# Router logits from the unscaled residual, and two modulation pairs moved behind the experts

**Profile.** One profiled execution on the slowest core, in us unless ns is written; L12 is line 12 of the kernel. 1 busy time (PEld: TensorE's weight loads), 2 busy tenths in 40 slices (PEclk: granted clock), 3 DMA queues, 4 the chain that ended last, 5 costly groups with the idle time before them and its releaser, 6 DMA issues.

```text
span 2266.3 us, 29442 instructions
## 1 busy us (share of the span) xinstructions
PE 1894.2 (84%) x12382; PEld 1267.1 (56%) x12382; DVE 744.8 (33%) x1716; ACT 334.8 (15%) x759; POOL 0.2 (0%) x4
## 2 busy tenths in 40 slices
PE   7999999966566666666666679999999999999999
PEld 4777788512111111111111137868889978688899
DVE  3656243300000000000000025572656545625654
ACT  4122031200000000000000010260210102612100
POOL 0000000000000000000000000000000000000000
PEclk9999999987887888787878789999999999999999
DMA  9365478999999999999999995524644555246441
GB/s 327 111 249 197 173 262 321 400 427 429 429 427 429 427 429 429 427 430 427 429 428 428 430 398 173 177 75 168 241 164 164 189 192 177 85 167 232 158 168 57
DMA packets 148022, 648.82 MB, mean 286 GB/s; under 512 B 10660, under 2 KB 17425, under 8 KB 123158
## 3 DMA queue, kind: packets, MB, share of 16 engines
q1 hardware_dynamic: 144124, 643.78, 71.8%
q10 hardware_dynamic: 3802, 3.65, 0.6%
HBM read 646.36 MB, written 1.05 MB: 286 GB/s over the span
## 4 chain that ended last, share of the span: by engine, by line
PE 58%; DMA 34%; DVE 5%; ACT 2%; issue 1%; SPq 0%; ACTq 0%; DVEq 0%
DMA ring<-in_w_exp 33%; PE bank L2073 15%; PE bank L922 12%; PE bank L2756 6%; PE bank L1856 4%; PE bank L1608 4%; PE bank L2671 3%; PE bank L1871 2%; PE bank L936 1%; PE bank L965 1%; DMA ring<-in_w_in 1%; PE bank L1533 1%; DVE scr L2582 1%; PE bank L800 1%; PE bank L963 1%
## 5 line engine op out<-in xcount | busy, mean ns | idle before, releaser
L1856 PE MATMUL bank<-ring,arena 128*32 128x512 f32 x1968 | 306.9, 758 | 205.3 <-DMA ring<-in_w_exp 194.9
L1856 PEld LDWEIGHTS bank<-ring,arena 128*32 128x32 f32 x1968 | 60.9, 124 | 433.9 <-DMA ring<-in_w_exp 313.8
L922 PE MATMUL bank<-hx,ring 128*128 128x256 f32 x1344 | 295.8, 382 | 5.5 <-DMA ring<-in_w_in 4.8
L922 PEld LDWEIGHTS bank<-hx,ring 128*128 128x128 f32 x1344 | 256.4, 191 | 43.4 <-DMA ring<-in_w_in 5.2
L1871 PE MATMUL bank<-ring,arena 128*32 128x512 f32 x1008 | 160.3, 776 | 82.6 <-DMA ring<-in_w_exp 71.8
L1914 DVE COPY arena<-bank 128x256 f32<-128x256 f32 x16 | 6.8, 425 | 524.5 <-PE bank L1861 524.5
L2073 PE MATMUL bank<-arena 128*128 128x256 f32 x672 | 151.0, 379 | 0.3 <-DVE arena L2122 0.3
L1871 PEld LDWEIGHTS bank<-ring,arena 128*32 128x32 f32 x1008 | 32.3, 130 | 193.1 <-DMA ring<-in_w_exp 115.6
L2073 PEld LDWEIGHTS bank<-arena 128*128 128x128 f32 x672 | 127.0, 190 | 17.5 <-DVE arena L2122 0.6
L1921 DVE COPY arena<-bank 128x256 f32<-128x256 f32 x16 | 6.8, 425 | 347.6 <-PE bank L1745 347.6
L2073 PE MATMUL bank<-ring,hx 128*128 128x256 f32 x448 | 105.8, 379 | 0.0
(11 more groups left out here) (494 smaller groups left out, 2296.1 us busy)
## 6 DMA issues: line engine op xcount, KB each, us to landing
ring<-in_w_exp SPq DMA_DIRECT2D x186, 2048.0 KB, 16.2
ring<-in_w_ada SPq DMA_DIRECT2D x36, 2048.0 KB, 11.1
ring<-in_w_in SPq DMA_DIRECT2D x29, 2048.0 KB, 8.7
ring<-in_w_ffn_in SPq DMA_DIRECT2D x20, 2048.0 KB, 8.0
ring<-in_w_ffn_out SPq DMA_DIRECT2D x10, 2048.0 KB, 7.9
ring<-in_w_out SPq DMA_DIRECT2D x6, 2048.0 KB, 11.1
arena<-in_w_exp SPq DMA_DIRECT2D x4, 2048.0 KB, 19.1
ring<-in_w_up_nsa SPq DMA_DIRECT2D x2, 2048.0 KB, 7.9
```

Of the source, the lines that this page charges most:

```text
L922: ins = pe.matmul(b[:, o:o + n], w[:, k, j * P:(j + 1) * P], h[:, k, :], start=k == 0, stop=k == KD - 1)
L1856: ins = pe.matmul(banks[s][32 * j:32 * j + 32, :], e_xe[:, 2 * t + kk, :], w[:, kk, 512 * j:512 * j + 512], start=t + kk == 0, stop=t + kk ...
```

**Starting point.**

| | before |
|---|---|
| time, median of 3 runs | 2270.7 us (2266.84 to 2270.88) |
| span of the profiled execution | 2266.3 us |
| TensorE matmul (PE) busy | 1894.2 us, 84% |
| VectorE (DVE) busy | 744.8 us, 33% |
| ScalarE (ACT) busy | 334.8 us, 15% |
| moved by DMA | 648.82 MB, mean 286 GB/s |
| chain that ended last | PE 58%, DMA 34% |
| of it: expert tiles into the ring | 33% |

**Computes.**

```python
hx2 = rmsnorm(x, g) * (1 + ada[4]) + ada[3]       # x: 256 tokens x 1024
aff = softmax(hx2 @ w_router)                     # 256 x 16
gate, idx = top_k(aff.T, 32)                      # per expert
xg  = hx2[idx]
ye  = (silu(xg @ w1) * (xg @ w3)) @ w2 * gate     # 1024 -> 2048 -> 1024, 16 experts
x   = x + ada[5] * scatter_add(ye)
# second block, layer l: needs ada_l = silu(c) @ w_ada_2[l] + b, six rows of 1024
```

**Change tried.** The router logits are computed from the residual itself, during the mixer's output projection: the router weights are multiplied by the norm's gain beforehand, the shift's share of the logits is one constant row, and each token's norm factor is multiplied on at the end. The token rows are turned with the gain alone and scaled when they are copied; the shift is added to the rows after they are gathered, in VectorE instead of a ScalarE copy. The late pairs -2 and -1 leave the routing stage: each layer of the second block now computes four pairs instead of three, the added one in the middle of its attention. The ring takes tiles 0 to 3 of the first expert, the space outside it tiles 4 to 9, so tiles 10 and 11 wait for tiles 0 and 1.

```diff
-    tiles("late-2_", later[16:18])
-    tiles("late-1_", later[18:20])
...
     def late_tiles(g):
-        tiles2(f"late{g}_", late[2 * g:2 * g + 2])
+        tiles2(f"late{g}_", later[20 + 2 * g:22 + 2 * g] if g < 0 else late[2 * g:2 * g + 2])
...
-        late_tiles(3 * l + 1)
+        late_tiles(4 * l - 1)
+        late_tiles(4 * l)
...
-                pe_linear_T(pe, f"mixout{p}{t}", f"{wo}{t}", merged, N, 4, None if t else f"merged{p}")
+                pe_linear_T(pe, f"mixout{p}{t}", f"{wo}{t}", merged, N, 4, None if t else f"merged{p}",
+                            (lambda j: pe_route_early(pe, 4 * t + j)) if p == 0 else None)
...
+            if p == 0:
+                dve_route_early(v)
+                DV.stage("mix0")
...
+                    if p == 0:
+                        dve_route_sum(v, 2 * t + i)
+                        DV.stage("mix0")
...
-    EXTRA = [(0, view(arena, 0, P, TILE)), (1, view(arena, 4096, P, TILE)), (2, view(arena, 8192, P, TILE)),
-             (3, view(arena, 12288, P, TILE)), (4, mg[:, :]), (9, scr[:, :])]
+    EXTRA = [(4, view(arena, 0, P, TILE)), (5, view(arena, 4096, P, TILE)), (6, view(arena, 8192, P, TILE)),
+             (7, view(arena, 12288, P, TILE)), (8, mg[:, :]), (9, scr[:, :])]
     extra_of = dict(EXTRA)
-    ring_of = {t: N_PRE + m for m, t in enumerate((5, 6, 7, 8, 10, 11))}
+    ring_of = {t: N_PRE + m for m, t in enumerate((0, 1, 2, 3, 10, 11))}
...
+    def dve_route_early(v):
+
+        dve_gain(v, "gain ffn0", gs, c_ffn[:, 0:8], adaX[0][:, 32:40], "adaX0b")
+        DV.stage("route")
+        v.wait_ge(*K.loaded("load_moe"))
+        v.wait_ge(*at("full mturn1"))
+        v.tensor_tensor(e_wrg, e_wr, spread(gs, 2, EXPERTS), ALU.mult).then_inc(*DV.step("router gained"))
+        v.tensor_tensor(e_wsh, e_wr, spread(adaX[0][:, 24:32], 2, EXPERTS), ALU.mult).then_inc(*DV.step())
+        v.wait_ge(*DV.last())
+        v.tensor_reduce(e_ws, e_wsh.rearrange("p k e -> p e k"), AX, ALU.add).then_inc(*DV.step("router shift"))
+        v.tensor_copy(e_shb, spread(adaX[0][:, 24:32], 2, CAP)).then_inc(*DV.step("shift wide"))
+        v.memset(e_eps, EPS).then_inc(*DV.step("eps"))
+        v.memset(e_y, 0.0).then_inc(*DV.step("y zero"))
...
+    def dve_route_sum(v, i):
...
+        for k in ((), (1,), (2, 3), (4, 5))[i]:
+            v.wait_ge(*at(f"route square{k}"))
+            if k > 1:
+                v.wait_ge(*DV.last())
+            v.tensor_tensor(e_sq[:, 0, :], e_sq[:, 0, :], e_sq[:, k, :], ALU.add).then_inc(*DV.step("squares summed"))
...
+    def pe_route_logits(pe, ks):
+        PE.stage("route")
+        for k in ks:
+            pe.wait_ge(*at(f"x mixed0 {k}"))
+            for c in range(NC):
+                ins = pe.matmul(bank_of("logits")[:, c * 16:(c + 1) * 16], xT[:, k, c * P:(c + 1) * P], e_wrg[:, k, :],
+                                start=k + c == 0, stop=True, skip_group_check=True)
+        ins.then_inc(*PE.step("full logits"))
...
+    def pe_route_early(pe, j):
+
+        stage = PE.cur
+        PE.stage("route")
+        if j == 0:
+            pe.wait_ge(*at("router shift"))
+            b = bank(pe, "router shift")
+            pe.matmul(b[:, 0:EXPERTS], ones[:, 0:P], e_ws, start=True, stop=True).then_inc(*PE.step("full router shift"))
+            pe.wait_ge(*at("shift wide"))
+            b = bank(pe, "shift rows")
+            for k in range(KD):
+                q = 32 * (k // 2)
+                ins = pe.matmul(b[q:q + 32, (k % 2) * P:(k % 2 + 1) * P], e_shb[:, k, :], ident[:, :], start=True, stop=True)
+            ins.then_inc(*PE.step("full shift rows"))
+            book.bank["logits"], book.bank["token sums"] = 6, 7
+            claim(pe, 6, "logits")
+            claim(pe, 7, "token sums")
+        elif j == 1:
+            pe_rope(pe)
+        elif j in (2, 4, 6):
+            pe_route_logits(pe, (j - 2, j - 1))
+        PE.cur = stage
...
     def pe_route(pe):
         PE.stage("route")
-        turn["n"] = 4
-        pe_late(pe, -2)
-        pe.wait_ge(*K.loaded("load_moe"))
-        b = bank(pe, "logits")
-        for k in range(KD):
-            pe.wait_ge(*at(f"h ffn0 done{k}"))
-            ins = pe.matmul(b[0:EXPERTS, 0:N], e_wr[:, k, :], h2[:, k, :], start=k == 0, stop=k == KD - 1)
-        ins.then_inc(*PE.step("full logits"))
-
-        def tokens(c, i):
-            b = bank(pe, f"htok{c}{i}")
+        sums = bank_of("token sums")
+        for n, k in enumerate((0, 6, 7)):
+            pe.wait_ge(*at("squares summed" if n == 0 else f"route square{k}"))
+            for c in range(NC):
+                ins = pe.matmul(sums[:, 2 * c:2 * c + 2], e_sq[:, k, c * P:(c + 1) * P], ones[:, 0:2], start=n + c == 0,
+                                stop=True, skip_group_check=True)
+        ins.then_inc(*PE.step("full token sums"))
+        pe_route_logits(pe, (6, 7))
+        pe.wait_ge(*at("x gained"))
+        for n, (c, i) in enumerate(((0, 0), (0, 1), (1, 0), (1, 1))):
+            key = f"htok{c}{i}"
+            book.bank[key] = (4, 5, 0, 1)[n]
+            b = claim(pe, book.bank[key], key)
             for j in range(4):
-                ins = pe.transpose(b[:, j * P:(j + 1) * P], h2[:, 4 * i + j, c * P:(c + 1) * P], ident[:, :])
-            ins.then_inc(*PE.step(f"full htok{c}{i}"))
...
+                ins = pe.transpose(b[:, j * P:(j + 1) * P], e_xg[:, 4 * i + j, c * P:(c + 1) * P], ident[:, :])
+            ins.then_inc(*PE.step("full " + key))
...
-        pe_late_turn(pe, -2)
-        pe_late(pe, -1)
-        PE.stage("route")
...
-        pe_late_turn(pe, -1)
...
-        act_late(act, -2)
         AC.stage("route")
+        act.activation(e_warm[:, 0:1], ones[0:1, 0:1], ACT.Sqrt).then_inc(*AC.step())
+        act.wait_ge(*at("full shift rows"))
+        act.copy(e_shx, bank_of("shift rows")[:, 0:256]).then_inc(*AC.step("free shift rows", "shift x"))
+
+        def square(k):
+            act.wait_ge(*at(f"x mixed0 {k}"))
+            act.activation(e_sq[:, k, :], xT[:, k, :], ACT.Square).then_inc(*AC.step(f"route square{k}"))
+
+        def gained(k):
+            act.wait_ge(*at("gain ffn0"))
+            act.activation(e_xg[:, k, :], xT[:, k, :], ACT.Identity, scale=gs[:, k:k + 1]).then_inc(*AC.step("x gained"))
...
+        act.wait_ge(*at("full token sums"))
+        act.activation(e_root, bank_of("token sums")[:, 0:4:2], ACT.Sqrt, bias=e_eps, scale=1.0 / D).then_inc(
+            *AC.step("free token sums", "token root"))
         act.activation(e_warm[:, 0:1], ones[0:1, 0:1], ACT.Exp).then_inc(*AC.step())
...
-                act.copy(e_htok[:, c, 512 * i:512 * i + 512], b[:, :]).then_inc(*AC.step(f"free htok{c}{i}", "h tokens"))
-        act_late(act, -1)
-        AC.stage("route")
-        act.wait_ge(*at("first gathered"))
-        act.copy(e_gx, banks[2][:, 0:256]).then_inc(*AC.step("first rows"))
+                act.activation(e_htok[:, c, 512 * i:512 * i + 512], b[:, :], ACT.Identity, scale=e_rs[:, c:c + 1]).then_inc(
+                    *AC.step(f"free htok{c}{i}", "h tokens"))
...
+        v.wait_ge(*at("token root"))
+        v.reciprocal(e_rs, e_root).then_inc(*DV.step("token scale"))
+        v.wait_ge(*DV.last())
         v.wait_ge(*at("full logits"))
...
-        v.tensor_copy(e_work, b[0:EXPERTS, 0:N]).then_inc(*DV.step("free logits", "logit rows"))
-        v.wait_ge(*at("full ltok"))
-        b = bank_of("ltok")
-        v.tensor_reduce(e_st[:, 0, :], b[:, 0:32].rearrange("p (c e) -> p c e", c=NC), AX, ALU.max,
-                                  negate=True).then_inc(*DV.step("logit max"))
+        for c in range(NC):
+            v.scalar_tensor_tensor(e_aff[:, c, :], b[:, c * 16:(c + 1) * 16], e_rs[:, c:c + 1], e_cb, ALU.mult,
+                                   ALU.add).then_inc(*DV.step("free logits"))
+        v.wait_ge(*DV.last())
+        v.tensor_reduce(e_st[:, 0, :], e_aff, AX, ALU.max, negate=True).then_inc(*DV.step("logit max"))
...
-        v.tensor_tensor(e_work, e_work, e_sel, ALU.mult).then_inc(*DV.step())
-        v.wait_ge(*DV.last())
-        v.tensor_scalar(e_pa[:, 0:N], e_work, 1.0, None, ALU.subtract).then_inc(*DV.step("slots"))
+        v.tensor_tensor(e_pa[:, 0:N], e_work, e_sel, ALU.mult).then_inc(*DV.step("slots"))
...
+        v.wait_ge(*at("shift x"))
+        v.wait_ge(*at("first gathered"))
+        v.tensor_tensor(e_gx, banks[2][:, 0:256], e_shx, ALU.add).then_inc(*DV.step("first rows"))
...
-            act.wait_ge(*at("gathered"))
-            act.copy(e_gx, banks[2][:, 0:256]).then_inc(*AC.step("rows"))
...
+            v.wait_ge(*at("gathered"))
+            v.tensor_tensor(e_gx, banks[2][:, 0:256], e_shx, ALU.add).then_inc(*DV.step("rows"))
...
@@ -2504,6 +2587,7 @@
         scores(2)
         turned(0)
         scores(3)
+        pe_late(pe, 4 * l - 1)
         turned(1)
...
         values(LAST)
-        pe_late(pe, 3 * l + 1)
+        pe_late_turn(pe, 4 * l - 1)
+        pe_late(pe, 4 * l)
...
```

(149 more changed lines are left out.)

4 lines of the change are left out of this document (removed).

**Effect.** The kernel needs nearly the same time, 0.18% less.

The changed kernel takes 2263.32 us in the median (13 runs, 2261.41 to 2268.14) where the kernel before takes 2268.67 us (13 runs): 5.35 us less. The ratio given for these runs is 0.9982 with a 95% interval of 0.9975 to 0.9989; it is not the quotient of the two medians, which is 0.9976. The profiled execution is the longest of the thirteen: it took 2268.14 us, its span is 2266.1 us beside 2266.3 us before. Its stretches therefore add up to less gain than the medians; a second trace of the same kernel stands with the experiments.

The account below looks back on a forecast made before the run. The prediction took the weight stream to bound the kernel around the change, at 428 GB/s. Experts ending 11 us earlier and pairs costing 4 us summed to -7 us: 2263.5 us, range 2257 to 2270.

Parts of the forecast that it names:

- one term: At the end of the experts: the gain there, put at 11 us in the forecast.
- the 0.2%: Whole kernel: faster by over 0.2% had chance 0.66, within 0.2% 0.24, slower by over 0.2% 0.10.
- Shorter routing: Routing: exponential at about 410.5 instead of 414.37 us, first expert at about 422.5 instead of 427.61 us.
- The small matmuls that went into the mixer: Mixer, ahead of routing: some 4 us of small matmuls added, an estimate.
- The lead at the end of the experts: Expert weight stream: tile 10 starts 13.5 us earlier, 2.5 us are lost again, so the experts end 11 us earlier.
- a hole of the stream: First expert: the stream waits for the ring's next slot, free only with tile 10's use; 2.5 us lost.
- The work moved back: Second block: two pairs return at 3.70 us plus about 0.4 us each, partly in idle time; cost about 4 us.

Follow-up runs that it names:

- zeros in both places: The changed kernel with matmuls of zeros added in TensorE's idle stretches of the routing and of the first expert: 2259.44 us, 0.9964 of the kernel before.

**Why the prediction was right in sign and range, and too large by one term.**

- **The outcome.** The change makes the kernel 5.35 us faster (median 2268.67 to 2263.32 us); a second series of both kernels gave 3.65 us (2267.92 to 2264.27 us). The ratio is 0.9982 in both, that is 0.18% faster, just short of the 0.2% above which the prediction had put 0.66 of its chance. 7 us were forecast, from 2270.7 us (3 runs) to 2263.5 us. That this comes so near to 2263.32 us is luck: over more runs the kernel before takes 2 us less, which makes up for a gain smaller than forecast. The main cause of the gain is an earlier restart of the expert weight stream, which bounds the experts at 425 GB/s. It waits until the first expert has used a tile in the ring; then it loads tile 10 of that expert, the first of its last two tiles. This restart comes at 427.7 instead of 439.7 us. With the old ring order put back and all else changed, it came at 435.3 us and the time was 2268.15 us, where the kernel before took 2267.72 us in the same series: without the new order nothing is left of the gain.
- **Shorter routing: right.** The exponential of the router was forecast at 410.5 and came at 410.10 us, the first expert at 422.5 and came at 422.54 us. The small matmuls that went into the mixer, estimated at 4 us, take 3.8 us up to 402 us.
- **The lead at the end of the experts: the step that failed.** It was forecast that tile 10 starts 13.5 us earlier, and that 2.5 us are lost in a hole of the stream when the next ring slot is not yet free, which leaves 11 us at the end of the experts. The mechanism was right and the sizes were off: tile 10 started 12.0 us earlier, the hole took 5.8 us in one traced execution and 2.2 us in another, and the experts ended 4.4 and 6.6 us earlier. The sum had 1.8 us for every tile of the first expert, and nothing for a lower clock or for lead that is lost behind the hole. The first tiles in fact ran at a granted clock of 0.50, the lower of TensorE's two levels (1.2 of 2.4 GHz), and the first four took 9.95 us where four took 7.07 us before. In the old kernel TensorE was busy for 3.90 of the 4 us from 420 us, with a pair of modulation matmuls, and kept 1.00; the change took that pair away, TensorE was busy for 1.95 of 4 us from 416 us, and the clock fell. With the two pairs moved and nothing else changed, the clock fell to 0.50 as well, and the first four tiles took 9.58 us. In one of the two traced executions of the changed kernel it fell once more in the pause in which the first expert waits for its hidden rows, and then tiles 8 and 9 ran slowly too and tile 10's slot came free later still. The Trainium skill says on the page TensorE: Matmul & The Clock Gate, section "What's actually happening", that a gate in front of the array passes half or all of the clock pulses by how busy the array has been; the traces agree, with 0.50 and 1.00.
- **Shown by holding the clock.** With matmuls of zeros in TensorE's idle stretches the clock stayed at 1.00 from 412 to 456 us, the hole was 1.7 us, and the experts ended 10.6 us earlier than before, which is 6.3 and 4.0 us more lead than in the two traces of the changed kernel. That 10.6 us is so near to the forecast 11 us is in part luck, since the restart then came 15.1 us earlier, and not 13.5, and some 2.8 us of lead were lost behind the hole. The kernel took 2259.44 us, 0.9964 of the kernel before. Of the 3.9 us by which it is faster than the changed kernel, 1.7 us come from the second block, where the zeros have no part but a gap in TensorE's work is missing; so the clock in the first expert is worth about 2 us in the median, an estimate from these two numbers. Zeros in the routing alone cured the first spell but not the second: 2261.78 us.
- **The work moved back: right in size, in part by chance.** The two pairs were forecast to cost 4 us in the second block: 8.2 us of work, of which 4 us fall into idle time. From the first norm behind the experts to the end the changed kernel took 927.2 us instead of 923.4 us: 3.8 us. TensorE's waits for VectorE in the attention fell from 9.1 to 4.4 us, so 4.7 us were hidden. Two terms that the sum did not have nearly cancel: the new gap of 1.3 us with no releaser in the profile, and the clock, which in the kernel before falls in one of the two waits that the pairs now fill (eight matmuls behind it take 1.55 instead of 0.87 us) and with the pairs stays at 1.00. In the two traces without the gap the same stretch took 925.5 and 926.2 us, so the pairs cost 2.1 and 2.8 us there. With most of the pairs' work cut it took 925.9 us, no less; the waits went back to 8.0 us and the clock fell in both. How much the pairs' matmuls themselves cost is thus not settled.
- **What the parts are worth.** The pairs moved alone made the old kernel 4.9 us slower (2272.66 against 2267.72 us). Moving traffic off a saturated stream gained nothing until the ring order let the stream use the room.
- **What stays open.** From the restart, less the hole, the lead was about 2 to 3.5 us larger than what was left at the end of the experts. About 1 us of that goes in a dip of the rate (290 to 346 GB/s) at 463 to 468 us, and in the second trace 1.2 us go in the last expert, whose matmuls run at the lower clock. Besides, in each of the four traces with a hole whose landings were followed through the loop (both of the changed kernel, both with zeros) one tile lands about 1.5 us late and the stream keeps that delay, as at 499.53 us with the zeros in both places, 6.4 us behind the tile before it where the step is 4.9 us; in the old kernel, and with the old ring order, no such step is above 0.3 us. What causes it is not known.

**What to carry to other kernels.**

When a stream through a small ring bounds a stage, ask which use frees each slot, and put the tiles that are used first where the next loads wait; taking bytes off the stream pays nothing while it still waits for the same use. Work that looks free on an engine may be what keeps its clock up: before taking matmuls out of a stretch ahead of a dense one, look at the granted clock there, and price the dense stretch at both levels. A moved piece of work is cheap where its engine was already waiting for another.

**What the runs showed that was not expected.**

- A clock that falls for a few microseconds on an engine that is not the bound delayed the end of the experts by 6.3 and 4.0 us in two traced executions, and cost about 2 us of 2263 in the median (an estimate), because TensorE's uses free the slots of the stream.
- The same pause fell out both ways: in one execution of the changed kernel the clock fell in the first expert's wait for its hidden rows (0.75 in the 4 us from 440 us, 0.50 in the next 4 us), in another, with the same matmuls, it stayed at 1.00. The changed kernel spread over 6.7 us (2261.41 to 2268.14, 13 runs), the one with zeros in both places over 1.7 us (2258.82 to 2260.51, 5 runs); the kernel before, over 4.9 us (13 runs), so the spread alone shows little. The Trainium skill describes in TensorE: Matmul & The Clock Gate, section "HAM oscillation — how this bites in real kernels", a kernel whose clock falls anew at each wait for a transfer; here the wait is one for VectorE and ScalarE, and the second trace shows that it need not fall.
- A pair put into a wait of the second block kept the clock at 1.00 there: the eight matmuls behind that wait took 0.87 us in all six traces with the whole pair, and 1.55 us in one of two places in the kernel before and in both with most of the pair cut.
- Matmuls that do nothing made the kernel 0.17% faster (2259.44 against 2263.32 us), though 1.7 of the 3.9 us come from the second block, by a gap whose cause is open.
